# PSUM banks of the feed-forward halves, order of the third norm, place of the state's decay, in a fused two-block layer kernel

## The diff under test

Three things. The tiles of the second halves (and of both halves of layer two's feed-forward, with the first convolution tile in bank 7) get banks 4 to 7 and are opened without a wait. In the third norm ScalarE makes the high parts of the last four blocks before their squares, and the row sums stand behind the third z tile on TensorE instead of the first; the memory norm's row sums wait for the first half's read-out. In the recurrence the first of VectorE's two sums with the identity is made ahead of the state's sum, and the state is multiplied by its decay behind the second.

```diff
--- before.py
+++ after.py
@@ -255,6 +255,7 @@
         lora_w = sem("lora_w")
         mem_out = sem("mem_out")
         rp_scan = sem("rp_scan")
+        rs_added = sem("rs_added")
         rp_rk = sem("rp_rk")
         rp_done = sem("rp_done")
         rc_t = sem("rc_t")
@@ -787,6 +788,9 @@
             w = columns(wi2, 512 + b * M, M)
             for c in range(2):
                 t, mm, v = feature_tile(w, c * P, P, hT, "v")
+                if not conv_jobs:
+                    t.bank, v = 7, bank[7][:]
+                    mm = [(v, mm[0][1])]
                 conv_jobs.append((t, mm, xbc[:, 2 * b + c, :], v, 2 * b + c))
         w = columns(wi2, 1280, 8)
         dt_job = token_tile(w, 0, 8, hT, range(TT), "v")
@@ -868,6 +872,12 @@
             t.bank = b
 
 
+        own_bank = [conv_jobs[0][0]]
+        for half in (ffn[0][2][1], *ffn[1][2], ff2_halves[1]):
+            for i, t in enumerate(half[1]):
+                t.bank = 4 + i
+                own_bank.append(t)
+
         nread = 0
         for halves in (ffn[0][2], ffn[1][2], ff2_halves):
             for hf, ts, ps, h in halves:
@@ -1105,7 +1115,7 @@
 
             def opened(t):
 
-                if t.n >= NBANK:
+                if t.n >= NBANK and t not in own_bank:
                     read_out(pe, [tiles[t.n - NBANK]])
 
             def arrived(w):
@@ -1162,7 +1172,11 @@
             def split_sum(halves, h0):
                 for hf, ts, ps, h in halves:
                     if hf == 1 and halves is ffn[1][2]:
-                        gemm(mem2_jobs, mem2_norm, mem2_norm)
+                        gemm(mem2_jobs[0:1], mem2_norm)
+                        read_out(pe, halves[0][1])
+                        row_sums(mem2_norm)
+                        gemm(mem2_jobs[1:], mem2_norm)
+                        pe.wait_ge(d_root, mem2_norm["r"] + 1)
                     for t in ts:
                         opened(t)
                     for w, k0, kk in ps:
@@ -1564,7 +1578,7 @@
             gemm(wo_jobs[1][EARLY:])
             swiglu_pe(ffn[1])
 
-            gemm(z_jobs, n1f, n1f)
+            gemm(z_jobs, n1f, n1f, 2)
             gemm(conv_jobs)
             gemm([dt_job])
 
@@ -1977,7 +1991,11 @@
                                 by_token(t, dst, v, tts, 8)
                     ready(k)
                     high(then, k)
-                    square(then, k)
+                    if k < 4 or f is ffn[0]:
+                        square(then, k)
+                if f is ffn[1]:
+                    for k in range(4, KC):
+                        square(then, k)
 
             if upto == "wo0":
                 return
@@ -2770,20 +2788,22 @@
                     V.tensor_copy(rT[:, :, ds], jn(bank[6][:, 0:384])).then_inc(rs_v, 1)
                 if not prep:
                     break
+                dve.wait_ge(rc_p, 6 * c + 1)
+                V.tensor_tensor(T2[:, :, 1, :].rearrange("p h (j n) -> p h j n", j=3),
+                                h3_(ALT[:, 0, :]), eyes, ALU.add)
                 if d >= 0:
                     dve.wait_ge(rs_t, RS_T.at("s", d))
-                    link(V.tensor_tensor(state[:], state[:], jn(bank[7][:, 0:384]), ALU.add))
-                    V.tensor_tensor(state[:], state[:], pc[:, :, d:d + 1].broadcast_to([P, JP, HD]), ALU.mult).then_inc(rs_v, 1)
-                    dve.wait_ge(rs_v, RS_V.at("s", d))
+                    V.tensor_tensor(state[:], state[:], jn(bank[7][:, 0:384]), ALU.add).then_inc(rs_added, 1)
                 else:
                     for j in range(3):
                         gn_shifts(j)
-                dve.wait_ge(rc_p, 6 * c + 1)
                 dve.wait_ge(rc_t, RC_T.at("eye", c))
-                V.tensor_tensor(T2[:, :, 1, :].rearrange("p h (j n) -> p h j n", j=3),
-                                h3_(ALT[:, 0, :]), eyes, ALU.add)
                 V.tensor_tensor(T2[:, :, 0, :].rearrange("p h (j n) -> p h j n", j=3),
                                 h3_(bank[5][:, 0:384]), eyes, ALU.add).then_inc(rc_v, 1)
+                if d >= 0:
+                    dve.wait_ge(rs_added, d + 1)
+                    V.tensor_tensor(state[:], state[:], pc[:, :, d:d + 1].broadcast_to([P, JP, HD]), ALU.mult).then_inc(rs_v, 1)
+                    dve.wait_ge(rs_v, RS_V.at("s", d))
                 for l in range(1, 6):
                     for f_, w_ in (("a", 0), ("b", 1)):
                         for h in range(2):
```

## The computation

```python
def first_block(x, mem, ...):
    for i in range(DEPTH):                       # DEPTH = 2
        ...                                      # mixer: attention (i = 0), recurrence (i = 1)
        x = x + jnp.concatenate([mix, cross], axis=-1) @ w_o[i]
        x = x + _swiglu(_rmsnorm(x, norm2[i]), w_ffn_in[i], w_ffn_out[i])
    return _rmsnorm(x, final_norm)

def _wkv7_scan(r, w, k, v, a, b):                # recurrence of layer two, 12 heads of 64
    def step(state, inp):
        r_t, w_t, k_t, v_t, a_t, b_t = inp
        sa = jnp.einsum('bhvk,bhk->bhv', state, a_t)
        state = state * w_t[:, :, None, :] + sa[..., None] * b_t[:, :, None, :] \
            + v_t[..., None] * k_t[:, :, None, :]
        return state, jnp.einsum('bhvk,bhk->bhv', state, r_t)

def second_block(x, mem, ...):
    h = x
    h = h + hybrid_mixer(rmsnorm(h, norm_mix_g), w_in, conv_w, ...)   # z, conv, dt, q, k, v from h @ w_in
    h = h + memory_cross_attention(rmsnorm(h, norm_xa_g), mem, norm_mem_g, ...)
    h = h + sqrelu_mlp(rmsnorm(h, norm_ff_g), w_ff1, w_ff2)
    return rmsnorm(h, final_g)
```

## Where the time went without the edit

| what | us |
|---|---|
| median of 3 runs (2240.88 to 2244.47) | 2242.49 |
| the profiled execution, its own time | 2244.11 |
| its span in the profile | 2242.4 |
| PE busy | 2094.8 (93%) |
| DVE busy / ACT busy / POOL busy | 1133.4 / 830.8 / 275.7 |
| PE on the chain that ended last | 80% of the span |
| PE waits on the low halves of the activation ahead of z (h_lo, L2319) | 4.9 in 2 |
| PE waits in the second half of layer two's feed-forward, on ACT L1816 | 1.1 |
| PE idle between the halves of the last feed-forward, DVE L2376 | 0.99 |
| PE waits for GpSimd ahead of row sums (L1146) | 2.8 in 2 |
| PE waits on the memory keys' read-out (L2347) | 3.3 |

### Profiler output for the unedited kernel

One profiled execution on the slowest core, in us unless ns is written; L12 is line 12 of the kernel. 1 busy time (PEld: TensorE's weight loads), 2 busy tenths in 40 slices (PEclk: granted clock), 3 DMA queues, 4 the chain that ended last, 5 costly groups with the idle time before them and its releaser, 6 DMA issues.

```text
span 2242.4 us, 36225 instructions
## 1 busy us (share of the span) xinstructions
PE 2094.8 (93%) x15473; PEld 1139.4 (51%) x15617; DVE 1133.4 (51%) x1744; ACT 830.8 (37%) x1350; POOL 275.7 (12%) x343
## 2 busy tenths in 40 slices
PE   6898889999999999899999999998998889999998
PEld 3556554444444344688844444554465435444444
DVE  4866764545432357655544545234537465655221
ACT  4334764232322674332242224233325435322122
POOL 2221331000000010222210000002002213000000
PEclk9999999999999999999999999998999999999999
DMA  6442003433222212000024332331320021333220
GB/s 141 126 135 57 2 1 85 115 101 95 100 97 87 91 57 76 21 22 4 4 76 113 94 113 94 104 127 52 112 95 20 15 80 38 113 94 113 94 94 38
DMA packets 203843, 173.61 MB, mean 77 GB/s; under 512 B 20416, under 2 KB 179332, under 8 KB 203684
## 3 DMA queue, kind: packets, MB, share of 16 engines
q1 hardware_dynamic: 202778, 170.34, 24.9%
q10 hardware_dynamic: 906, 0.96, 0.2%
HBM read 169.18 MB, written 2.10 MB: 76 GB/s over the span
## 4 chain that ended last, share of the span: by engine, by line
PE 80%; DVE 9%; ACT 6%; issue 3%; POOL 1%; ACTq 0%; DMA 0%; DVEq 0%; POOLq 0%
PE banks L1132 45%; PE banks L1175 17%; PE banks L1450 4%; PE banks L1229 2%; ACT w_hi L1736 1%; PE banks L1249 1%; POOL arena L980 1%; DVE w_lo L2299 1%; PE banks L1462 1%; PE banks L1207 1%; PE banks L1190 1%; PE banks L1638 1%; PE banks L1562 1%; ACT arena L1838 1%; ACT arena L2133 1%
## 5 line engine op out<-in xcount | busy, mean ns | idle before, releaser
L1132 PE MATMUL banks<-arena,w_hi 128*128 128x512 bf16 (+3 forms) x2099 | 613.9, 373 | 7.2 <-DVE arena L2319 4.7
L2299 DVE TENSOR_TENSOR w_lo<-wring,w_hi 128x2048 bf16<-128x2048 f32 (+3 forms) x162 | 357.6, 2208 | 470.7 <-ACT w_hi L1736 467.0
L1736 ACT ACTIVATE w_hi<-wring 128x2048 f16<-128x2048 f32 (+3 forms) x162 | 294.9, 1822 | 453.6 <-PE banks L1175 267.6
L1132 PE MATMUL banks<-arena,w_lo 128*128 128x512 f16 (+1 forms) x1080 | 403.3, 373 | 3.2
L1175 PE MATMUL banks<-arena,w_hi 128*128 128x512 f16 (+1 forms) x1179 | 356.0, 381 | 10.8 <-DVE xT L2376 4.4
L1132 PEld LDWEIGHTS banks<-arena,w_hi 128*128 128x128 f16 x2160 | 210.8, 98 | 252.9 <-DVE arena L2319 8.0
L980 POOL TENSOR_TENSOR arena<-arena,ntmp 128x512 f32<-128x512 f32 (+1 forms) x79 | 103.1, 1305 | 1260.5 <-ACT ntmp L1766 1254.2
L1132 PE MATMUL banks<-h_hi,w_hi 128*128 128x512 f16 (+1 forms) x576 | 222.1, 386 | 14.7 <-DVE w_lo L2299 8.4
L1175 PE MATMUL banks<-arena,w_lo 128*128 128x512 f16 x608 | 231.6, 381 | 2.0
L1132 PE MATMUL banks<-h_hi,w_lo 128*128 128x512 f16 (+1 forms) x576 | 221.2, 384 | 2.4 <-issue 0.4
L1132 PE MATMUL banks<-h_lo,w_hi 128*128 128x512 bf16 (+1 forms) x537 | 206.0, 384 | 0.0
(11 more groups left out here) (404 smaller groups left out, 2707.9 us busy)
## 6 DMA issues: line engine op xcount, KB each, us to landing
wring<-in_w_ffn_in SPq DMA_DIRECT2D x88, 512.0 KB, 4.6
wring<-in_w_ff SPq DMA_DIRECT2D x32, 1024.0 KB, 5.2
wring<-in_w_ffn_out SPq DMA_DIRECT2D x20, 1024.0 KB, 5.0
wring<-in_rw_w_in SPq DMA_DIRECT2D x11, 1024.0 KB, 5.1
wring<-in_w_in SPq DMA_DIRECT2D x11, 1024.0 KB, 5.0
wring<-in_nsa_w_in SPq DMA_DIRECT2D x7, 1024.0 KB, 5.2
wring<-in_w_mem_kv SPq DMA_DIRECT2D x4, 1024.0 KB, 5.1
wring<-in_w_o SPq DMA_DIRECT2D x4, 1024.0 KB, 5.0
```

The source lines that it names most:

```text
L1132: last = mm(v, p[0], p[1], start=(i == 0), stop=(i == len(prods) - 1))
L1736: A(w_hi[:, at[0] % NSPLIT, 0:w["size"]], wring[:, w["slot"], 0:w["size"]], ACT.Copy).then_inc(split_hi, 1)
L2299: V.tensor_tensor(w_lo[:, sl, 0:w["size"]], wring[:, w["slot"], 0:w["size"]], w_hi[:, sl, 0:w["size"]], ALU.subtract).then_inc(split_lo, 1)
```

## A guess before measuring

The prediction took TensorE (93% busy) to bound the kernel; bank waits 5.4, third norm 12.5 and recurrence 2.5 us sum to 20.4, so 2242.5 - 20.4 = 2222 us, range 2217 to 2231.

## Timing with the edit

The edit saved 1.3% of the run time.

The changed kernel takes 2212.84 us (median of 4 runs, 2211.69 to 2217.38), the kernel before 2241.76 in the same comparison: 28.9 us less, ratio 0.9872, 95% interval 0.9859 to 0.9885.

The account below looks back on a forecast made before the run.

Parts of the forecast that it names:

- the third norm: Last feed-forward matmul to fourth z tile's end: 25 to 26 us instead of 38.3, so 12.5 us saved.
- The feared way to a slower kernel: Third norm: GpSimd ends later, row sums wait before the fourth tile, clock 0.50; costing 25 us, 2247 us; slower 0.02.
- two half-to-half waits: Second halves no longer open behind the first's evictions; one wait cost 3.4 us, the other about 1.0.
- one behind the memory projections: Bank wait behind the memory projections ends: 1.1 us, part of 5.4 us for the bank waits.
- the recurrence: ScalarE, idle only 0.24 us, becomes the limit; first two chunks half a microsecond each, six others 0.25: 2.5 us.
- The wait ahead of layer one's second half: Bank wait behind the first half's evictions goes, priced at 3.4 us.
- The 1.0 us of the last feed-forward: Bank wait ahead of the last feed-forward's second half goes: about 1.0 us.
- The wait added ahead of the memory norm's row sums: Costs about 1.2 us but falls before a 3.3 us wait for the same normalization; counted as nothing.

## Afterwards

### Why the prediction was wrong

The direction and the largest term were right; the sum was 8.5 us short (20.4 forecast, 28.9 measured), and the time fell below the range of 2217 to 2231 us.

The main cause of the measured outcome, and nearly half of it, is the third norm. With ScalarE's high parts before its squares, the row sums behind the third z tile and the first convolution tile in bank 7, the stage is 13.6 us shorter by the traces of the kernels before and after; with that whole norm put back alone it was 13.2 us longer again and the kernel took 2229.7 us instead of 2212.8. The forecast was 12.5 by the same mechanism: the first tile's waits on low halves go, tiles fill the time in which GpSimd adds, and the half clock goes. The fourth z tile ended 24.8 us after the last feed-forward matmul (38.3 before), where 25 to 26 were forecast. What the forecast did not say is how the parts depend on each other: with the row sums alone put back behind the first tile, TensorE idles 10.1 us and the stage is 15.6 us longer, worse than the whole old norm (13.2), because squares behind the highs make GpSimd end later (15.7 us after the last feed-forward matmul instead of 13.5). The feared way to a slower kernel, row sums that wait for a later GpSimd and a clock of 0.50 behind it, was thus a real one, and only the place of the row sums closes it. It closes it by little: GpSimd was done 0.07 us before TensorE came to the row sums, which nothing in the forecast promised.

Step that failed, first: the count of the bank waits that go. The forecast took two half-to-half waits and one behind the memory projections. The diff gives both halves of layer two own banks, and the first of them used to open behind ScalarE's table load and two copies of memory tiles, a wait of 3.1 us in the list of the kernel before:

```profile
PE banks L1175 <- ACT arena L1746: 3.1, 1, 3.1
```

It was not counted. The traces of the kernels before and after differ by 4.7 us there. With that wait alone put back the half opened 3.4 us later, the stage was 5.0 us longer with the lower clock behind the wait, and the kernel took 2217.0 us, 4.2 more.

Second: in the recurrence ScalarE, idle only 0.24 us ahead of its copy of the next product, was to become the limit. 2.5 us were forecast, 5.1 came, as 0.84 us in each of six chunks and next to nothing in the first and the third; with the order put back alone the stage was 5.2 us longer and the kernel took 2218.1 us. ScalarE did become busy without a gap ahead of that copy, but the product that reads the copy stands behind a group norm product of 0.85 us on TensorE, and TensorE's waits for these copies stayed at 3.8 us. The idle time ahead of an instruction was read as the slack of the chain; the slack ends where its result is read.

Third, a size: a removed wait was priced at its idle time. The wait ahead of layer one's second half cost 3.4 us idle and about 1.7 at the lower clock behind it; with that wait alone put back the stage was 5.3 us longer, and with the same wait filled with 15 matmuls nobody reads only 3.6, the clock staying at 1.00. The prediction priced the clock in the third norm and left it out here. The 1.0 us of the last feed-forward came as forecast (1.1 by the traces; it was not put back alone); its gap of 0.99 us cost no clock.

The 1.1 us behind the memory projections did not show (-0.4) in the trace of the kernel after, because 1.7 us were lost there at the lower clock. Of the eight other traces with the same code in that place, four lost them too; in the other four the stage was 1.7 us shorter, which makes a gain of 1.3, about the size forecast. Why the clock fell in some and not in others stays open. The wait added ahead of the memory norm's row sums (1.1 us) was made up, as forecast, by a shorter wait for the norm (3.3 us before, 1.9 after).

In sum: 4.7 not counted, 2.6 in the recurrence, 1.9 of layer one's term, mostly clock, 1.1 in the third norm, less 1.5 at the memory projections: 8.8 by the traces, where the medians say 8.5.

### What to carry to other kernels

Go through the diff tile by tile and look up the wait ahead of each in TensorE's list, also of those the description doesn't stress. When TensorE is the bound, price a wait of about 3 us at its idle time and half as much again for the clock behind it (here 3.4 us cost 5.3, and 3.1 cost 4.7 to 5.0); a single wait of 1.0 or 2.1 us cost its idle time alone, and one of 1.9 us sometimes 1.7 us more. When a sum on a slow engine and the product's operands come from one queue, order the operands first and move the reader of the sum behind independent tiles. The first step without the second was worse than neither (stage 15.6 us longer against 13.2); the second without the first kept about half of the gain (7.1 us longer). Idle time ahead of an instruction on an engine that isn't the bound doesn't limit what can be won: look where its result is read.

### What the runs showed of the hardware

The granted clock falls to its lower level behind some gaps and not behind others of the same length. Behind a gap of 3.4 us (layer one, kernel before) it was 0.57 for 4 us; behind one of 2.1 us ahead of a convolution tile it stayed at 1.00. Behind the memory projections the same code had a gap of 1.93 us in one trace and 1.95 in another; the stretches that follow (kernel after, then the one whose layer-two half waits):

```profile
1449.80:1456.00 6.20, 6.14 (x41) 0.72 0.83 268
```

```profile
1454.00:1460.00 6.00, 4.99 (x46) 1.00 0.65 200
```

That is 1.7 us of difference without any difference in the program there, more than the smaller terms of the forecast. The attention stages of the third block differed by up to 3.8 us between traces of the same code.

Matmuls of 512 columns start 0.43 us apart at the lower level (1544.92 and 1545.35 in the kernel before) and 0.22 at the full one. The Trainium skill, "TensorE: Matmul & The Clock Gate", section "Wait — 56ns, not 53.3ns?", states 426.7 and 215.7 ns for these; the trace agrees. Its section "What's actually happening" says that the gate follows how busy the engine has been recently; the run with the filled gap agrees: with the same wait the clock stayed at 1.00 where TensorE was kept busy through it, and fell where it idled.
